# A decoder layer on eight cores: another order of weight preparation around the output projection, and another last stretch

**Profile.** One profiled execution on the slowest core, in us unless ns is written; L12 is line 12 of the kernel. 1 busy time (PEld: TensorE's weight loads), 2 busy tenths in 40 slices (PEclk: granted clock), 3 DMA queues, 4 the chain that ended last, 5 costly groups with the idle time before them and its releaser, 6 DMA issues.

```text
span 1354.2 us, 22415 instructions; the slowest of 8 cores (1349.5 to 1354.2 us)
## 1 busy us (share of the span) xinstructions
PE 1312.1 (97%) x9157; PEld 1273.6 (94%) x9157; DVE 755.2 (56%) x1261; ACT 588.0 (43%) x843; POOL 345.3 (26%) x174
## 2 busy tenths in 40 slices
PE   6999999999999999999999999999989999899996
PEld 6999999999999999999999889898979999789996
DVE  3223222224685767858532313687687774877773
ACT  5333432324452534425233223654465555455563
POOL 3555555656002020100335342332600000000000
PEclk9999999999999999999999999999999999799998
DMA  7543443432442543525644232221213022748880
GB/s 214 172 157 109 137 128 110 132 103 78 132 139 91 165 133 113 161 87 164 145 163 136 88 125 63 78 66 44 79 54 103 32 63 96 246 144 276 267 264 18
DMA packets 52062, 171.80 MB, mean 127 GB/s; under 512 B 7924, under 2 KB 10612, under 8 KB 51960
## 3 DMA queue, kind: packets, MB, share of 16 engines
q1 hardware_dynamic: 46592, 158.82, 37.7%
q0 software_dynamic: 2304, 8.39, 1.9%
q10 hardware_dynamic: 3064, 3.16, 1.2%
HBM read 167.92 MB, written 2.42 MB: 126 GB/s over the span
## 4 chain that ended last, share of the span: by engine, by line
PE 88%; DVE 6%; issue 2%; ACT 2%; DMA 1%; SPq 0%; DVEq 0%; ACTq 0%
PE ps L460 37%; PE ps L777 10%; PE ps L473 9%; PE ps L583 7%; PE ps L1646 3%; PE ps L475 3%; PE ps L923 3%; PE ps L1637 3%; PE ps L1972 2%; PE ps L1978 1%; DMA raw<-in_w_tiles 1%; PE ps L1441 1%; DVE wl L416 1%; PE ps L562 1%; PE ps L1708 1%
## 5 line engine op out<-in xcount | busy, mean ns | idle before, releaser
L416 POOL TENSOR_TENSOR wl<-raw,wh 128x1024 fp32r<-128x1024 f32 x123 | 298.8, 2444 | 575.8 <-ACT wh L411 575.5
L411 ACT CAST wh<-raw 128x1024 fp32r<-128x1024 f32 x236 | 244.0, 1046 | 374.8 <-PE ps L460 130.8
L460 PE MATMUL ps<-xb,wh 128*128 128x320 f32 x1408 | 267.3, 311 | 0.0
L460 PEld LDWEIGHTS ps<-xb,wh 128*128 128x128 f32 x1408 | 221.5, 189 | 4.7 <-issue 4.0
L460 PE MATMUL ps<-xa,wh 128*128 128x388 f32 x800 | 206.8, 340 | 0.0
L416 DVE TENSOR_TENSOR wl<-raw,wh 128x1024 fp32r<-128x1024 f32 x113 | 137.1, 1221 | 54.1 <-ACT wh L411 53.8
L460 PE MATMUL ps<-xb,wl 128*128 128x320 f32 x704 | 161.0, 310 | 0.0
L460 PEld LDWEIGHTS ps<-xa,wh 128*128 128x128 f32 x800 | 146.0, 188 | 0.0
L460 PE MATMUL ps<-xa,wl 128*128 128x388 f32 x400 | 135.9, 340 | 0.0
L854 DVE TENSOR_TENSOR acc_b<-acc_b,ps 128x640 f32<-128x640 f32 x80 | 65.6, 821 | 99.3 <-PE ps L777 99.3
L460 PEld LDWEIGHTS ps<-xb,wl 128*128 128x128 f32 x704 | 118.4, 189 | 0.0
(11 more groups left out here) (293 smaller groups left out, 2772.3 us busy)
## 6 DMA issues: line engine op xcount, KB each, us to landing
raw<-in_w_tiles SPq DMA_DIRECT2D x262, 512.0 KB, 4.2
raw_more<-in_w_tiles SPq DMA_DIRECT2D x32, 512.0 KB, 5.3
acc_b<-in_xb_t SPq DMA_DIRECT2D x8, 320.0 KB, 4.9
acc_a<-in_xa_t SPq DMA_DIRECT2D x8, 194.0 KB, 7.8
x_scratch<-cy ACTq DMA_DIRECT2D x1, 528.0 KB, 2.7
out_k_t<-ka ACTq DMA_DIRECT2D x1, 528.0 KB, 11.2
x1o<-x_scratch ACTq DMA_DIRECT2D x1, 528.0 KB, 3.9
out_y_t<-x1o ACTq DMA_DIRECT2D x2, 264.0 KB, 2.1
```

The lines of the kernel that those rows point to most:

```text
L411: act.copy(high(n), raw_tile(n)).then_inc(S["w_high"], 1)
L416: eng.tensor_tensor(low(n), raw_tile(n), high(n).bitcast(F32), ALU.subtract) \
L460: mm = pe.matmul(out, w(n, kb * P, (kb + 1) * P), x[:, part, kb, cols], start=(kb == 0 and k == 0), stop=(kb == KB - 1 and k == 2))
```

**Old kernel.**

- median of 3 runs: 1426.26 us (1357.58 to 1486.35)
- the profiled execution: 1356.06 us
- its span on the slowest core (core 2): 1354.2 us
- spans of the eight cores: 1349.5 to 1354.2 us
- granted TensorE clock, mean over the span: 0.987 to 0.992
- data moved by DMA on core 2: 171.80 MB, mean 127 GB/s

**Computes.**

```
x   <- LN1(alpha*x + 0.5*SwiGLU_1(x))
h    = x @ w_in -> q | k | v | conv_in | gates
A    = stick-breaking attention(q, k, v)
B    = causal depthwise conv (31 taps) of GLU(conv_in) -> LN -> swish -> w_proj_b
mix  = (sigmoid(g_a) * (A @ w_proj_a) + sigmoid(g_b) * B) @ w_out
x   <- LN2(alpha*x + mix)
x   <- LN3(alpha*x + 0.5*SwiGLU_2(x))
```

**Change tried.**

- `VALUE_SLOT` goes from 27 to 28, and the sample's transposes and their copies from `CHAIN_SLOT + 2` to `CHAIN_SLOT + 3`.
- The low parts of `w_out`'s tiles 3 and 6 and of the second FFN's second tile are made by GpSimd.
- `mix_act` casts one weight tile ahead of each `mx` copy instead of all eight of `w_proj_a` ahead of the first; ahead of the norm it has cast six tiles of the second FFN instead of eight.
- `mix_dve` makes one weight low in each turn of the first projection, ahead of `mix_low` instead of behind it, and makes the rest later; two of the second FFN's are made behind the centring and none are waited for ahead of it beyond the third.
- The last down tile takes its output blocks in the order 6, 7, 0 to 5 and signals after block 2. The residual sums are made in two groups of three blocks beside the one of blocks 6 and 7, and the mean's matmuls wait for each group.
- The table that holds Ln and Exp is loaded right behind the last Silu. The last norm's scaling by the reciprocal root is two DVE operations of four blocks each, and the multiplication with the norm's weight moves into ACT's shift.

```diff
--- before.py
+++ after.py
@@ -52,7 +52,7 @@
 NORM_SLOT = 20
 PAGE_SLOT = 20
 CHAIN_SLOT = 24
-VALUE_SLOT = 27
+VALUE_SLOT = 28
 PAIR_SLOT = 32
 PB_SLOTS, PB_LATE = (35, 36, 43), 6
 PB_EARLY = len(PB_SLOTS)
@@ -170,6 +170,8 @@
 
 def low_by(n):
 
+    if STREAM[n] in (("out", 3), ("out", 6), ("f2", 0, 1)):
+        return "pool"
     if n < 3 or n >= PLACE["kb", 0]:
         return "dve"
     if CONV_FIRST <= n < CONV_END:
@@ -1160,7 +1162,7 @@
                                        pg[:, page_slot(page), e * P:(e + 1) * P], start=(e == 0), stop=(e == KB - 1))
                         if e == KB - 1:
                             mm.then_inc(S["s_scores"], 1)
-            if s == CHAIN_SLOT + 2:
+            if s == CHAIN_SLOT + 3:
                 pe.wait_ge(S["s_a"], 1)
                 pe.wait_ge(S["s_z"], 3)
                 pe.wait_ge(S["ln_log"], 1)
@@ -1214,7 +1216,7 @@
             elif s == CHAIN_SLOT + 1:
                 act.wait_ge(S["s_log"], 1)
                 act.activation(es[:, :], es[:, :], ACT.Exp).then_inc(S["s_a"], 1)
-            elif s == CHAIN_SLOT + 2:
+            elif s == CHAIN_SLOT + 3:
                 act.wait_ge(S["s_turned"], 1)
                 act.copy(sat[:, 0:PAGES, :], ps[:, 6, :].rearrange("p (k r) -> p k r", k=PAGES)).then_inc(S["s_at"], 1)
                 act.copy(sat[0:DQ, PAGES, :], ps[0:DQ, 7, 0:SROWS]).then_inc(S["s_at"], 1)
@@ -1888,12 +1890,12 @@
         def mix_act(act):
             highs_to(act, W_PA + 1)
             hi_part(act, ax, cy, "b_o", KB, slice(KB - 2, KB))
-            highs_to(act, W_OUT)
+            highs_to(act, W_PA + 4)
             for m in range(KB):
+                highs_to(act, W_PA + m + 5)
                 act.wait_ge(S["mix_done"], m + 1)
                 act.copy(mx[:, m, 0, :], mixr[:, m, :]).then_inc(S["mix_hi"], 1)
-                highs_to(act, W_OUT + m + 1)
-            highs_to(act, W_FF2 + KB)
+            highs_to(act, W_FF2 + 6)
             ln_act_square(act, 1, x1o, lsq)
             ln_act_rstd(act, 1, 7, tlog[:, 0, :], tlog[:, 1, :])
             for kb in range(KB):
@@ -1922,11 +1924,10 @@
                 dve.tensor_tensor(mixr[:, m, :], sig_a[:, m, :], tsum[:, t % 2, :], ALU.mult).then_inc(S["mix_a"], 1)
                 dve.wait_ge(S["mix_a"], t + 1)
                 dve.tensor_tensor(mixr[:, m, :], mixr[:, m, :], sig_b[:, m, :], ALU.add).then_inc(S["mix_done"], 1)
+                lows_dve(dve, W_PA + m + 4)
                 if m:
                     mix_low(m - 1)
-                lows_dve(dve, W_PA + RING + min(2 * m + 2, m + 4))
             mix_low(KB - 1)
-            lows_dve(dve, W_OUT + KB)
             dve.wait_ge(S["x1_back"], 16)
             for m in range(KB):
                 t = KB + m
@@ -1934,10 +1935,10 @@
                 dve.scalar_tensor_tensor(out=x1o[:, m, :], in0=x1o[:, m, :], scalar=ALPHA, in1=tsum[:, t % 2, :],
                                          op0=ALU.mult, op1=ALU.add).then_inc(S["res_done"], 1)
                 dve.sem_inc(S["mix_a"], 1)
-                if m:
-                    lows_dve(dve, W_FF2 + m)
-            lows_dve(dve, W_FF2 + KB)
+                if m < KB - 1:
+                    lows_dve(dve, W_OUT + m + 5)
             ln_dve_centre(dve, 1, x1o, 6)
+            lows_dve(dve, W_FF2 + 5)
             for kb in range(KB + 1):
                 if kb < KB:
                     ln_dve_scale(dve, 1, x1o, tlog[:, 1, :], kb)
@@ -1964,7 +1965,8 @@
                 tile_ready(pe, n)
                 pe.wait_ge(S["h_lo"], j + 1)
 
-                for d in range(KB):
+                last = j == FT - 1
+                for d in (6, 7, 0, 1, 2, 3, 4, 5) if last else range(KB):
                     bank = 2 + d % 6
                     if d < 6:
                         out = ps[:, bank, 0:2 * NQ]
@@ -1977,6 +1979,8 @@
                         for k, (w, x) in enumerate(((high, 0), (high, 1), (low, 0))):
                             mm = pe.matmul(ps[:, bank, 2 * NQ:3 * NQ], w(n, d * P, (d + 1) * P), hx[:, j % 3, x, :],
                                            start=False, stop=(j == FT - 1 and k == 2), skip_group_check=True)
+                    if last and d == 2:
+                        mm.then_inc(S["down_out"], 1)
                 mm.then_inc(S["w_used"], 1)
 
             up(0)
@@ -1986,7 +1990,7 @@
                     up(j + 2)
                 down(j)
             keep_warm(pe, 2, 0)
-            ln_pe(pe, 2, acc2, 0, "y_sum", [3] * 6 + [1] * 2)
+            ln_pe(pe, 2, acc2, 0, "y_sum", [3] * 3 + [5] * 3 + [1] * 2)
             keep_warm(pe, 1, 1)
             ln_pe_var(pe, 2, 1, lsq)
 
@@ -2004,11 +2008,14 @@
                 highs_to(act, PLACE["f2", j, 1] + KB + 1)
                 if j >= 2:
                     highs_to(act, PLACE["d2", j - 2] + KB + 1)
+            nc.scalar.preload_act_table_set("natural_log_exp_and_others")
             ln_act_square(act, 2, acc2, lsq)
             ln_act_rstd(act, 2, 1, tlog[:, 0, :], tlog[:, 1, :])
             for h, half in enumerate(HALVES):
+                act.wait_ge(S["ln_scaled"], KB + 2 + h)
                 for kb in range(half.start, half.stop):
-                    ln_act_shift(act, 2, acc2, x1o[:, kb, :], kb, "ln_aff")
+                    act.activation(x1o[:, kb, :], acc2[:, kb, :], ACT.Identity, bias=lnp[:, 7, kb:kb + 1],
+                                   scale=lnp[:, 6, kb:kb + 1]).then_inc(S["ln_aff"], 1)
                 act.wait_ge(S["ln_aff"], KB + half.stop)
                 act.dma_start(O["y_t"][:, half, :], x1o[:, half, :]).then_inc(S["y_saved"], 16)
 
@@ -2035,19 +2042,26 @@
                 dve.wait_ge(S["h_hi"], j + 1)
                 dve.tensor_tensor(hx[:, j % 3, 1, :], h, hx[:, j % 3, 0, :].bitcast(F32), ALU.subtract) \
                     .then_inc(S["h_lo"], 1)
-            dve.wait_ge(S["w_used"], W_END)
+            dve.wait_ge(S["down_out"], (KB - 1) * (2 * FG - 1) + 2 * KB)
             dve.wait_ge(S["acc2_done"], KB)
             dve.scalar_tensor_tensor(out=acc2[:, 6:8, :], in0=acc2[:, 6:8, :], scalar=ALPHA, in1=ps[:, 2:4, 2 * NQ:3 * NQ],
                                      op0=ALU.mult, op1=ALU.add).then_inc(S["y_sum"], 1)
-            dve.tensor_reduce(hbuf[:, 0:6, :], ps[:, 2:8, 0:2 * NQ].rearrange("p d (h n) -> p d n h", h=2),
-                              mybir.AxisListType.X, ALU.add).then_inc(S["y_sum"], 1)
-            dve.wait_ge(S["y_sum"], 2)
-            dve.scalar_tensor_tensor(out=acc2[:, 0:6, :], in0=acc2[:, 0:6, :], scalar=ALPHA, in1=hbuf[:, 0:6, :],
-                                     op0=ALU.mult, op1=ALU.add).then_inc(S["y_sum"], 1)
-            dve.wait_ge(S["y_sum"], 3)
+            for n, d in enumerate((0, 3)):
+                if d:
+                    dve.wait_ge(S["w_used"], W_END)
+                dve.tensor_reduce(hbuf[:, d:d + 3, :],
+                                  ps[:, 2 + d:5 + d, 0:2 * NQ].rearrange("p d (h n) -> p d n h", h=2),
+                                  mybir.AxisListType.X, ALU.add).then_inc(S["y_sum"], 1)
+                dve.wait_ge(S["y_sum"], 2 * n + 2)
+                dve.scalar_tensor_tensor(out=acc2[:, d:d + 3, :], in0=acc2[:, d:d + 3, :], scalar=ALPHA,
+                                         in1=hbuf[:, d:d + 3, :], op0=ALU.mult, op1=ALU.add).then_inc(S["y_sum"], 1)
+            dve.wait_ge(S["y_sum"], 5)
             ln_dve_centre(dve, 2, acc2, 0)
-            for kb in range(KB):
-                ln_dve_scale(dve, 2, acc2, tlog[:, 1, :], kb)
+            dve.wait_ge(S["ln_rstd"], 3)
+            dve.wait_ge(S["ln_sq"], 5)
+            for h, half in enumerate(HALVES):
+                dve.tensor_tensor(acc2[:, half, :], acc2[:, half, :],
+                                  tlog[:, 1, :].unsqueeze(1).broadcast_to([P, KB // 2, NQ]), ALU.mult).then_inc(S["ln_scaled"], 1)
 
 
 
```

**Predicted.** PE works 97% of the span, but DVE bounds the two projections. The terms -1.8 - 6.2 + 1.75 - 2.1 sum to -8.3 us, 1356.06 to 1347.8 (chance 0.55, own range 1344 to 1352); whole range 1341 to 1360.

**Effect.** New time over old: 0.9955, so close to no change.

The changed kernel takes 1350.53 us (median of 20 runs, 1348.17 to 1469.49), the kernel before 1357.83 in the same sitting (20 runs, from 1354.9 to 1505.47). In some executions the cores of a die show a lower granted clock and take longer; the ratio, 0.9955 with a 95% interval of 0.9942 to 0.9968, is of the others, while in the sittings of e4 to e6, e8 and e10 to e12 one or both dies were so in nearly every execution of every kernel, and their times are compared only within the sitting. The change takes 6.1 us less, 4.3 to 7.9. Forecast were 8.3 us less and 1347.8 us; the time comes near, the size of the gain is not reached, and the traces show steps of the forecast that missed, in both directions. The profiled execution took 1351.37 us.

What follows compares the result with a forecast made beforehand.

Steps and rivals of the forecast that it cites:

- Middle, -1.8: Sample attention's transposes, one slot later: PE's wait for an exponential goes, 1.8 us won.
- Turns and mx 6: Projections: DVE turns of 2.34 us with at most one low; PE takes up mx 6 5.5 us earlier; ten low-clock pairs.
- Three lows on GpSimd: nothing at cost now: Projections: GpSimd makes three weight lows, 2.40 us each, up to 2.98 beside DVE, in time for PE, at no cost.
- the edit does not do what it says: Rival, chance 0.05: GpSimd's lows drag through SBUF interfaces shared with DVE, 1.7 us; 1349.5, or 1355 without the projections' gain.
- Norm 1, -6.2: Norm ahead of the second FFN: squares begin at 1192.1 against 1198.29, 6.2 us earlier, projections' gain included.
- loads set the pace: Rival, chance 0.2: weight loads limit norm 1 and the second FFN's start; only 1.8 us won, 1354.3.
- Start of the FFN, +1.75: Second FFN's start: fewer tiles ready and three casts delay a gate reduce, so PE stalls 1.75 us.
- The end, -2.1: After PE's last down matmul: sums, mean matmuls, table load and scaling together win 2.1 us, between 1.0 and 2.9.
- Sums -0.5: The end: residual sums in pieces, begun 0.7 us sooner, end 2.66 behind PE instead of 3.2; 0.5 us won.
- scaling +0.9: The end: last norm's scaling in halves starts ACT 0.3 us later and lengthens its eight operations by 0.6; 0.9 us lost.
- Exp's load -1.3: The end: the Exp's table load of 1.28 us leaves the path; 1.3 us won.
- mean matmuls: The end: three mean matmuls instead of six follow the last sum, half of 2.43 us; 1.2 us won.

Runs made afterwards that it cites:

- e4: Kernel before with only the new end (the changed second-FFN functions): 1401.34 us against 1403.13.
- e6: Kernel before with only the lows of w_out tiles 3 and 6 and the second FFN's second tile on GpSimd: 1404.59 us against 1403.13.
- e8: Changed kernel with all weight lows on DVE, two of them made where DVE waits for PE: 1392.43 us against 1403.13 before, ratio 0.9924.
- e10: Changed kernel with e8's lows and casts and lows reordered in the second FFN's first two units: 1403.51 us against 1411.44 before, ratio 0.9944.
- e12: e10 with the old last-norm scaling and nine filler matmuls on PE ahead of mx 5 and mx 6: 1401.43 us against 1411.44 before, ratio 0.9929.
- e1: Changed kernel with GpSimd's three weight lows back on DVE: 1363.1 us against 1371.74 for the kernel before, ratio 0.9947.
- e7: Changed kernel with ten filler matmuls on PE ahead of its wait for mx 6: ratio to the kernel before 0.9951.
- e11: Changed kernel with the last norm scaled as in the kernel before: 1408.07 us against 1411.44 before.

**Why the prediction was right where it was, and where it failed.**

**Middle, -1.8: right.** The wait of 1.77 is gone, and nothing took its place.

**Turns and mx 6: right up to the block.** Pace 2.34, turn 7 at 16.2, low clock for about ten pairs: as forecast. That ACT's casts and the loads keep up was right too.

**"Three lows on GpSimd: nothing at cost now": wrong, the step that failed.** It named the deadline of each low for PE, and looked at what a DVE operation does to GpSimd (2.40 to 2.98). The price fell on the other side: on DVE, which was the bound, and whose next operation had two SBUF inputs. 0.29 became 2.13, and 0.30 became 2.50. The rival that held this mechanism ("the edit does not do what it says") had the place and the right sentence beside it, but priced it by GpSimd's stretch alone, 1.7 us at worst, and the two blocks are 4.0 on core 2. The Trainium skill (GPSIMD Engine Reference, Specifications) says that GpSimd's SBUF interfaces are contended by DVE instructions with two SBUF inputs; these traces agree, and here it is the DVE operation that waits. The row to price it by was in the trace of before, where the two engines met at 982 us:

```profile
982.40 0.42 DVE L481 TENSOR_REDUCE clog<-ps 128x132 f32<-128x264 f32 x1
982.86 2.05 DVE L1420 TENSOR_TENSOR sig_b<-sig_b,clog 128x132 f32<-128x132 f32 x1
```

```profile
982.40 2.36 POOL L416 TENSOR_TENSOR wl<-raw,wh 128x1024 fp32r<-128x1024 f32 x1
```

A product of 128x132 that takes 0.30 elsewhere takes 2.05 on core 2, and ends 0.15 behind the low. The prediction read the GpSimd line's spread and not that of the DVE lines beside it.

**Norm 1, -6.2: mis-sized for the same reason.** Measured -2.3 on core 2, -2.9 as a mean. Its own reasoning (f5's load behind f0's low, then the cast) held: on core 2 f0's low came 4.6 late and the squares 3.9. e8, without the GpSimd lows and with two lows in DVE's idle time, which the forecast did not have, reaches 37.8 where it says 38.2; e1, in the forecast's order with all lows on DVE, 39.6. The rival "loads set the pace" was not needed: in e12 the squares follow PE's clock by 2.2.

**Start of the FFN, +1.75: half right.** The stall is 1.60 where it appears, in the changed kernel on core 2 alone, in e8 on seven cores. Missing was that this stall is followed by 1.2 GHz for 15 pairs on a core that was at full clock, +3.0, and that a core whose clock is already low has no stall to show. As a mean the stretch grew by 0.8 against 1.05, which is luck: seven of the eight cores have no stall and grew for other reasons, and the core that sets the end grew by 4.2. In e8 a core with the same stall takes 128.9 where core 2 of the changed kernel takes 130.5, since the low clock behind it ends sooner. The Trainium skill (TensorE: Matmul & The Clock Gate, HAM oscillation) has a kernel that pauses between bursts keep dropping to half rate; core 2 agrees at 1170 and at 1210, but core 4 of e7 had the same wait, 1.63, and a clock of 1.00 in the five microseconds around and behind it.

**The end, -2.1: the parts right, the clock missed.** From PE's last down matmul the gain is 3.8 on core 2, where 2.1 was forecast. Sums -0.5 (measured 0.4 on core 1, 3.21 to 3.48 less the 0.7), scaling +0.9 (1.1 by e11), Exp's load -1.3 (gone from the path). The Trainium skill (ScalarE: Activation LUTs, What ACT_TABLE_LOAD costs) would have added a drain of 1.38; the ends of core 1 hold no room for it: 16.5 to 15.9 with a sum 0.7 earlier is 1.3, and the four parts alone make 0.4 + 0.7 + 1.3 - 1.1 = 1.3. The mean matmuls were taken from a row at a lowered clock, 2.43; at full clock they take 1.62, so halving is worth 0.7 (1.62 to 0.94) and not 1.2. The variance at full clock, -1.7 on core 2, was in no term. With the mean matmuls' 1.5 there, the parts make the 3.8. Errors of clock, a cost in the FFN and gains in the two norms, nearly cancel on core 2, and what the blocks cost remains; that they cancel is luck.

So core 2 gained 4.6 where 8.3 were forecast: costs of 3.9 (ahead of the squares, with the two blocks) and 3.2 (the FFN, with the clock behind the stall) were missed, and so were gains of 1.7 at the variance of norm 1 and 1.7 in the end. The median of the time gained more than core 2 of this one execution.

**To carry to other kernels.**

Before moving elementwise work to GpSimd, look in the trace for short DVE operations with two SBUF inputs beside a GpSimd operation: their longest times are the price, and the path to read is DVE's, not GpSimd's. Work that a bound engine must do is best put where it waits anyway, as the low in the gap. And take durations from rows at the clock that the place will have: a dip of the clock that goes from one stretch can come back in another, as core 2's did. A gain in one engine's pace can also move an operation into a block that it had missed, as in e7.

**What the runs showed of the hardware.**

- A DVE operation on 128x132 with two SBUF inputs that starts inside a GpSimd subtraction of 128x1024 ends 0.15 to 0.16 us behind it: 0.30 becomes 2.13 and 2.50. One reading PSUM alone beside it keeps its 0.43. It is the same in e6 (2.13, 2.14) and in the kernel before (2.05); without GpSimd's lows in the projections (e1, e8, e10, e12) there is none between turn 0 and the norm. A DVE subtraction of 128x1024 that starts inside a GpSimd one takes 3.41 instead of 1.22 and ends 1.08 behind it (e7).
- PE's wait of 1.60 at full clock was followed by 15 pairs at 0.43 instead of 0.235 on core 2 of the changed kernel; in e8 the same wait of 1.60 to 1.63 stood beside clocks of 0.66 to 0.70 in the five microseconds around or behind it (cores 0, 2 and 4), and on core 4 of e7 beside 1.00. Ten short matmuls ahead of mx 6 (e7), or three and six ahead of mx 5 and mx 6 (e12), kept the granted clock at 1.00 where it had been 0.50.
